# Hybrid decoder layer: positions added to rows in compression, last norm's statistics on ScalarE, block choice in nine pieces, first mix tile's low weights last

## What was changed

Five edits. (1) The positions are added by VectorE to the rows that the compression reads; the one-column matmuls and the bias go, and GpSimd's shifted copies take every second row. (2) The block choice is spread over units, and the mask is turned three units and placed two units earlier. (3) The mix's first tile takes its low weights after all other terms. (4) In the last norm ScalarE takes mean and variance by accumulating copies, VectorE does both remaining passes, GpSimd does none. (5) GpSimd splits the first chunk's rows before it issues its first DMAs.

```diff
@@ SyncE
             sp.wait_ge(S["sp_made"], 7 * NCH)
+            sp.dma_start(pe2[:, :, :], a["cmp_pe"]).then_inc(S["pe_in"], 16)
             sp.dma_start(w2[:, :, :, :], a["cmp_w2"]).then_inc(S["cw_in"], 16)
-            sp.dma_start(pe2[:, :, :], a["cmp_pe"]).then_inc(S["cw_in"], 16)
@@ TensorE, compression
             for n, src in enumerate((VC2, KC2)):
-                pe.wait_ge(S["shifted"], 2 + n)
                 if n:
+                    pe.wait_ge(S["cw_in"], 32)
...
                 for m in range(2):
-                    ps = bank[2 * n + m]
-                    for s in range(16):
-                        pe.matmul(ps[:, 0:NCMP], w1[n][:, s, m * P:(m + 1) * P],
-                                  src[:, 2 * s:2 * s + 16 * (NCMP - 1) + 1:16], start=(s == 0), stop=(s == 15))
-                for m in range(2):
-                    pe.wait_ge(S["cw_in"], 48)
-                    for s in range(16):
-                        mm = pe.matmul(bank[4 + 2 * n + m][:, 0:1], w1[n][:, s, m * P:(m + 1) * P],
-                                       pe2[:, n, s:s + 1], start=(s == 0), stop=(s == 15))
+                    for k in range(16):
+                        if m == 0 and k % 8 == 0:
+                            pe.wait_ge(S["pe_added"], 2 * n + 1 + k // 8)
+                        s = (k + 8) % 16
+                        at = 2 * s + s // 8
+                        mm = pe.matmul(bank[2 * n + m][:, 0:NCMP], w1[n][:, s, m * P:(m + 1) * P],
+                                       src[:, at:at + 16 * (NCMP - 1) + 1:16], start=(k == 0), stop=(k == 15))
                     mm.then_inc(S["ch_made"], 1)
...
-            pe.wait_ge(S["e_made"], 3)
+            pe.wait_ge(S["e_made"], 2)
@@ TensorE, attention
-                    if i >= 8 and n + 2 == first_slc[i]:
+                    if i >= 8 and n + 2 == first_slc[i] - 3:
                         turn_mask(i)
@@ TensorE, mix(t)
+                if t == 0:
+                    for m in range(2):
+                        for k in range(KD):
+                            if m == 0:
+                                pe.wait_ge(S["wh_made"], k + 1)
+                            pe.matmul(into(m), y_high[0][:, k, :], w_high[:, k, cols(m)], start=(k == 0), stop=False)
+                            pe.matmul(into(m), low[:, k, :], w_high[:, k, cols(m)], start=False, stop=False)
+                    for m in range(2):
+                        for k in range(KD):
+                            if m == 0:
+                                pe.wait_ge(S["wl_made"], k + 1)
+                            mm = pe.matmul(into(m), y_high[0][:, k, :], w_low[k // 4][:, k % 4, cols(m)],
+                                           start=False, stop=(k == KD - 1))
...
@@ ScalarE, compression
-                    act.activation(hbias[:, 2 * n + m:2 * n + m + 1], bank[4 + 2 * n + m][:, 0:1], ACT.Copy
-                                   ).then_inc(S["cd_step"], 1)
-                    act.wait_ge(S["cd_step"], 2 * n + m + 1)
-                    act.activation(hT[n][:, m, 0:NCMP], bank[2 * n + m][:, 0:NCMP], ACT.Silu,
-                                   bias=hbias[:, 2 * n + m:2 * n + m + 1]).then_inc(S["ch_out"], 1)
+                    act.activation(hT[n][:, m, 0:NCMP], bank[2 * n + m][:, 0:NCMP], ACT.Silu).then_inc(S["ch_out"], 1)
@@ ScalarE, last norm
+            def mean(t):
+                act.wait_ge(S[f"x6_in{t}"], 16)
...
+                act.activation(junk[2 * (t % 2)], x6[t], ACT.Copy, scale=-1.0 / D, accum_out=b6[t][:, 12:13]).then_inc(S["s6_in"], 1)
             def deviation(t):
                 act.wait_ge(S["s6_in"], t + 1)
-                act.activation(b6[t][:, 14:15], b6[t][:, 13:14], ACT.Sqrt, bias=C(C_EPS2, 1)).then_inc(S["s6_out"], 1)
-
-            def divide(t):
-                act.wait_ge(S["c6"], t + 1)
-                act.wait_ge(S["fin6"], t + 1)
-                act.activation(x6[t], x6[t], ACT.Copy, scale=b6[t][:, 15:16]).then_inc(S["n6"], 1)
...
+                act.activation(junk[2 * (t % 2) + 1], x6[t], ACT.Square, bias=b6[t][:, 12:13], accum_out=b6[t][:, 13:14]
+                               ).then_inc(S["v6"], 1)
+                act.wait_ge(S["v6"], t + 1)
+                act.activation(b6[t][:, 14:15], b6[t][:, 13:14], ACT.Sqrt, scale=1.0 / D, bias=C(C_EPS2, 1)
+                               ).then_inc(S["s6_out"], 1)
@@ VectorE, compression
+            def add_positions(n, rows):
+                ve.wait_ge(S["pe_in"], 16)
+                ve.wait_ge(S["shifted"], 2 + n)
+                pairs = rows.rearrange("p (b j two) -> p b j two", j=8, two=2)
+                for half in (1, 0):
+                    ve.tensor_tensor(pairs[:, :, :, half], pairs[:, :, :, 0],
+                                     pe2[:, n, None, 8 * half:8 * half + 8].to_broadcast((P, P, 8)), ALU.add
+                                     ).then_inc(S["pe_added"], 1)
...
                 q = step(ve.reciprocal(sd, sd))
                 need(q)
+                if c == NCH - 1:
+                    add_positions(0, VC2)
                 for n in range(2):
                     ve.tensor_tensor(yT[:, 2 + n, cols], yT[:, 2 + n, cols], sd, ALU.mult).then_inc(S["zed"], 1)
...
+            add_positions(1, KC2)
@@ VectorE, attention: sums and importance, cut in nine, at cmp_at[i] + 0, 1, 2, 4, 5, 6, 7, 8
-                    if i >= 8 and n + 2 == first_slc[i]:
+                    if i >= 8 and n + 2 == first_slc[i] - 2:
                         rows_of_mask(i)
...
                     if n == cmp_at[i]:
                         sums(i)
+                    if n == cmp_at[i] + 1:
+                        shares(i)
                     if n == cmp_at[i] + 2:
-                        importance(i)
+                        over_heads(i)
+                    if n == cmp_at[i] + 4:
+                        over_blocks(i)
+                    if n == cmp_at[i] + 5:
+                        forced(i)
+                    if n == cmp_at[i] + 6:
+                        best_eight(imp[0], imp[1])
+                    if n == cmp_at[i] + 7:
+                        best_eight(imp[1], imp[0])
+                    if n == cmp_at[i] + 8:
+                        mask_of_rest(i)
@@ VectorE, last norm
-            def statistics(t):
...
-                step(ve.bn_stats(st[:, 0:6], x6[t][:, 0:512]))
-                q = step(ve.bn_stats(st[:, 6:12], x6[t][:, 512:1024]))
-                need(q)
-                ve.bn_aggr(st[:, 12:14], st[:, 0:12]).then_inc(S["s6_in"], 1)
...
+            for t in range(NT):
+                st = b6[t]
                 ve.wait_ge(S["s6_out"], t + 1)
                 ve.reciprocal(st[:, 15:16], st[:, 14:15]).then_inc(S["fin6"], 1)
+                ve.scalar_tensor_tensor(x6[t], x6[t], st[:, 12:13], ln2_g, ALU.add, ALU.mult).then_inc(S["c6"], 1)
+                ve.wait_ge(S["c6"], t + 1)
+                ve.wait_ge(S["fin6"], t + 1)
+                ve.scalar_tensor_tensor(x6[t], x6[t], st[:, 15:16], ln2_b, ALU.mult, ALU.add).then_inc(S["p6"], 1)
@@ GpSimd
+            low_x(0)
             po.dma_start(consts, a["consts"]).then_inc(S["const_in"], 16)
...
-            for c in range(NCH):
+            for c in range(1, NCH):
                 low_x(c)
...
-            po.tensor_copy(VC2[0:64, :], KC2[64:128, :]).then_inc(S["shifted"], 1)
-            po.tensor_copy(VC2[64:128, 0:SEQ - 1], KC2[64:128, 1:SEQ]).then_inc(S["shifted"], 1)
+            po.tensor_copy(VC2[0:64, 0:SEQ:2], KC2[64:128, 0:SEQ:2]).then_inc(S["shifted"], 1)
+            po.tensor_copy(VC2[64:128, 0:SEQ:2], KC2[64:128, 1:SEQ:2]).then_inc(S["shifted"], 1)
             po.wait_ge(S["shifted"], 2)
-            po.tensor_copy(KC2[64:128, 0:SEQ - 1], KC2[0:64, 1:SEQ]).then_inc(S["shifted"], 1)
+            po.tensor_copy(KC2[64:128, 0:SEQ:2], KC2[0:64, 1:SEQ:2]).then_inc(S["shifted"], 1)
...
-            po.wait_ge(S["l2_in"], 32)
-            for t in range(NT):
-                po.wait_ge(S["n6"], t + 1)
-                po.tensor_tensor(x6[t], x6[t], ln2_b, ALU.add).then_inc(S["p6"], 1)
```

More of the change, by code:

```diff
@@ L309, in hybrid_layer @@
         hT = [carve(2, P) for _ in range(2)]
-        hbias = carve(4)
         kct = carve(2, P)
@@ L379, in hybrid_layer @@
         ln2_g, ln2_b = carve(D), carve(D)
+        junk = [carve(D, at=SLOT4 + 16 * NT + n * D) for n in range(4)]
         b6 = [carve(16, at=SLOT4 + 16 * n) for n in range(NT)]
@@ L391, in hybrid_layer @@
                   "xr_in0", "xr_in1", "g_in0", "g_in1", "y_added", "y_free", "idx_made", "idx_y_made", "hot_made", "idx_sum", "idx_ready", "out6", "c6", "p6",
-                  "mk_in", "yb_done", "cw0_in", "cw_in", "k_high", "k_low", "shifted", "ch_made", "ch_out",
+                  "mk_in", "yb_done", "cw0_in", "cw_in", "k_high", "k_low", "shifted", "pe_in", "pe_added", "ch_made", "ch_out",
                   "cc_made", "cc_out", "s_made", "max_made", "prob_made", "t_made", "pt_made", "o_made",
```

(88 more changed lines are left out.)

## The program it belongs to

```python
def compress_blocks(kv, pe, w1, w2):                 # blocks of 32 rows, stride 16, 64 wide
    idx = jnp.arange(n_cmp)[:, None] * 16 + jnp.arange(32)[None, :]
    blocks = kv[:, idx] + pe
    hid = jax.nn.silu(blocks.reshape(b_, n_cmp, 32 * 64) @ w1)
    return hid @ w2

# attention of 128 queries at a time (16 tiles), 4 heads, 3 branches
imp = jnp.einsum('bqhn,nj->bqj', p_cmp, overlap)     # p_cmp: softmax over 127 compressed keys
imp = jnp.where(forced[None], FORCE, imp)
imp = jnp.where((slc_start[None, :] <= tpos[:, None])[None], imp, NEG)
_, sel = lax.top_k(imp, 16)                          # 16 of 32 key blocks
...
mix = jnp.concatenate([y_a, y_b, y_c, y_d], axis=-1) @ w_out
x = layer_norm(DN_ALPHA * x + mix, ln1_g, ln1_b)
x = layer_norm(DN_ALPHA * x + moe_ffn(x, ...), ln2_g, ln2_b)    # x: 2048 x 1024, float32
```

## Where the time went without the edit

| | |
|---|---|
| median of 3 runs | 2111.04 us (2110.59 to 2114.72) |
| profiled execution: time, span | 2113.32 us, 2111.5 us |
| TensorE busy | 1890.1 us (90%) |
| VectorE busy | 1317.1 us (62%) |
| ScalarE busy | 662.0 us (31%) |
| GpSimd busy | 613.3 us (29%) |
| chain that ended last | PE 77%, DVE 13%, DMA 3%, POOL 3%, ACT 2% |
| stages by the trace | compression 462 to 516 us, attention to 999, mix to about 1225, experts to 2047, last norm to 2111 |

### Profiler output for the unedited kernel

How to read it: one execution, slowest core, us unless ns; L and a number is a source line. 1 busy time by engine, 2 the same in 40 slices (tenths; PEclk the granted TensorE clock), 3 DMA queues, 4 the chain that set the end, 5 groups by cost and what they waited for, 6 DMA issues and landing times.

```text
span 2111.5 us, 30449 instructions
## 1 busy us (share of the span) xinstructions
PE 1890.1 (90%) x10248; PEld 1596.2 (76%) x10249; DVE 1317.1 (62%) x2033; ACT 662.0 (31%) x1353; POOL 613.3 (29%) x460
## 2 busy tenths in 40 slices
PE   6979999989999999998999947987999999999950
PEld 5758888869888888887788846876788888888840
DVE  1887787862667777776644456889854443444018
ACT  2222212213454444445211132322233333333323
POOL 1020202010121212111211103663455555555429
PEclk9999999997999999999999968998999999999975
DMA  6846465541000000001333352787655455554346
GB/s 233 298 162 214 166 221 170 179 159 52 1 1 1 1 1 1 1 1 59 103 111 119 110 199 85 254 321 281 200 184 176 110 179 178 179 179 139 79 114 244
DMA packets 61857, 288.66 MB, mean 137 GB/s; under 512 B 6944, under 2 KB 7072, under 8 KB 55104
## 3 DMA queue, kind: packets, MB, share of 16 engines
q1 hardware_dynamic: 44832, 225.86, 29.3%
q0 software_dynamic: 16928, 61.52, 12.3%
HBM read 223.39 MB, written 63.96 MB: 136 GB/s over the span
## 4 chain that ended last, share of the span: by engine, by line
PE 77%; DVE 13%; DMA 3%; POOL 3%; ACT 2%; issue 1%; SPq 0%; POOLq 0%; DVEq 0%; ACTq 0%
PE bank L841 18%; PE bank L860 9%; PE bank L770 8%; PE bank L716 7%; PE bank L587 5%; PE bank L588 5%; PE bank L593 5%; PE bank L677 5%; PE bank L697 4%; DVE at L1674 4%; POOL at L1860 2%; DVE at L1707 2%; PE bank L827 1%; PE bank L548 1%; PE bank L787 1%; PE bank L629 1%
## 5 line engine op out<-in xcount | busy, mean ns | idle before, releaser
L841 PE MATMUL bank<-at,at 128*128 x1920 | 462.7, 397 | 26.4 <-DVE at L1674 21.7
L841 PEld LDWEIGHTS bank<-at,at 128*128 128x128 f32 x1920 | 364.4, 192 | 103.3 <-issue 27.7
L1707 DVE CAST at<-at 128x1024 fp32r<-128x1024 f32 x176 | 124.0, 765 | 271.3 <-DMA at<-in_w_exp 271.3
L1674 DVE TENSOR_TENSOR at<-at,at 128x1024 fp32r<-128x1024 f32 x192 | 278.5, 1512 | 1.8
L860 PE MATMUL bank<-at,at 128*128 x960 | 226.8, 392 | 5.1 <-POOL at L1821 5.1
L587 PE MATMUL bank<-at,at 128*128 128x512 f32 x512 | 209.5, 409 | 7.6 <-DVE at L1244 7.6
L860 PEld LDWEIGHTS bank<-at,at 128*128 128x128 f32 x960 | 182.0, 190 | 43.4 <-issue 5.4
L716 PE MATMUL bank<-at,at 128*128 128x65 f32 x1648 | 212.3, 272 | 0.0
L1442 DVE COPY at<-bank 128x512 f32<-128x512 f32 (+1 forms) x211 | 142.9, 677 | 108.9 <-PE bank L697 108.9
L716 PEld LDWEIGHTS bank<-at,at 128*128 128x128 f32 x1648 | 205.8, 196 | 0.1
L593 PE MATMUL bank<-at,at 128*128 128x512 f32 x512 | 201.6, 394 | 4.1 <-POOL at L1747 4.1
(11 more groups left out here) (264 smaller groups left out, 2629.6 us busy)
## 6 DMA issues: line engine op xcount, KB each, us to landing
at<-in_w_exp SPq DMA_DIRECT2D x48, 2048.0 KB, 9.7
at<-w_in_parts SPq DMA_DIRECT2D x96, 512.0 KB, 3.3
w_in_parts<-at SPq DMA_DIRECT2D x32, 512.0 KB, 4.6
at<-in_xT SPq DMA_DIRECT2D x8, 1024.0 KB, 6.2
at<-in_w_in SPq DMA_DIRECT2D x32, 256.0 KB, 3.8
at<-in_x SPq DMA_DIRECT2D x16, 512.0 KB, 3.6
x_rows<-at POOLq DMA_DIRECT2D x16, 512.0 KB, 3.8
sum_rows<-at POOLq DMA_DIRECT2D x16, 512.0 KB, 3.8
```

The costliest lines, as they stand in the source:

```text
L841: mm = pe.matmul(ps[:], x_[:, k, :], part(slot, at + k * DE, DE), start=(k == 0 and n == 0), stop=(k == KD - 1 and n == 2))
L1674: ins = ve.tensor_tensor(w_parts[:, s, k:k + D], w_in_slot[s][:, k:k + D], w_parts[:, s, WT_N + k:WT_N + k + D].bitcast(F32), ALU.subtract)
L1707: ins = ve.tensor_copy(w_parts[:, s, WT_N + k:WT_N + k + D], w_in_slot[s][:, k:k + D])
```

## On the chip

The kernel now needs 3.3% less time.

The changed kernel takes 2046.3 us (median of 4 runs, 2043.24 to 2047.22) where the kernel before took 2112.88 us beside it: ratio 0.9671, 95% interval 0.9652 to 0.9689, some 67 us less.

What follows compares the result with a forecast made beforehand. Each of five stages had its own limit, among them TensorE in compression and attention and ScalarE in the last norm. Gains of 20 + 11 + 4 + 1.5 + 10 = 46.5 us gave 2064.5 us, range 2053 to 2077.

Steps and rivals of the forecast that it cites:

- the failed step: Attention: TensorE's 17.0 us wait for exps perhaps halves, its 8.0 us wait for mask rows nearly vanishes; gain 11 us.
- Compression: Compression stage, bound by TensorE: one-column matmuls of some 22 us go, waits and later second weights cost some; gain 20 us.
- Start: Start of the kernel: the earlier split of the first rows is worth 1.5 us by less DMA traffic.
- First mix tile: Mix's first tile: 9 matmuls instead of 27 follow the last low weight, at 0.24 us each; gain 4 us.
- Last norm: Last norm: ScalarE paces at 2.75 us a tile instead of GpSimd's 3.2; 7 us plus 3 behind the last tile, 10 us.
- The way to a slower end: Last norm: ScalarE table loads between Square and Sqrt add 41 us; with doubled passes (37 us) and no attention gain, about 2143 us.

## Review

### Why the prediction missed: the attention was worth three times its estimate

The kernel became 66.6 us faster (2112.88 to 2046.3 us), where 46.5 were forecast. Most stages came out near their estimates; one term, the attention, was badly sized.

**Attention, the failed step.** In the attention a unit's scores go through VectorE (maximum) and ScalarE (exp) before TensorE transposes them. The prediction said that TensorE's waits for these exps (17.0 us) would only halve, since pieces of 1 us still exceed what VectorE has left in a unit, that those for mask rows (8.0 us) would nearly vanish, and that no more was to be gained: 11 us. These two terms alone add up to some 16.5, and no row accounts for the difference; even so the forecast would have stayed 13 us above the measured time. Measured: 32.5 us, the largest part of the whole gain and the main cause of the miss. They are 19.5 us of TensorE's idle time and 13.0 of its busy time. The main cause of the gain is the cutting of VectorE's two uninterrupted runs of block choice into eight pieces: with the two runs alone put back the attention was 22.1 us longer. Both halves of the step were wrong.
First, a piece longer than VectorE's slack of one unit (0.5 us by the trace) does not stop TensorE for the excess. An exp normally ends about 0.95 us before the transpose that needs it (one over at 838.15, its transpose at 839.09), so a run of VectorE is nearly hidden up to about that length and made up over the next units. With the eight pieces joined into four runs of 1.05 to 1.6 us the attention took 455.8 us instead of 449.6. With the old runs of 2.7 and 2.4 us put back it took 471.7, and with only the second of them 465.9. The work was the same in all of these; what differed was the length of one uninterrupted run.
Second, the waits were not the whole price. In the eight tiles that choose blocks TensorE's idle time fell by 19.4 us and its busy time by 11.2. Of the latter 9.8 lie in four tiles whose granted clock (its share of 2.4 GHz) had been 0.94 to 0.96 and was 1.00 after. The prediction had no term for this. How much of a stop comes back as lower clock differs from run to run: one execution with one stop of some 1.2 us a tile lost about 5 us of clock in a single tile, another with two stops a tile (up to 1.5 us) held 1.00 in every tile but one.
The early placing of the mask is the smaller part: with it alone put back the wait for mask rows was 8.0 us again and the attention 7.1 us longer, 2.7 of which were clock in tiles that it doesn't touch. With both edits put back the attention was 29.6 us longer. That is 3 more than 22.1 and 4.4 together; a lower clock in six tiles of that run (0.95 to 0.98) is the likely cause, which no run isolates. The remaining 2.9 of the 32.5 us come back with neither edit, and 2.0 of them are the clock of the first tile.

**Compression, close.** The one-column matmuls were to give back about 22 us and did: the stage behind its first product went from 54.0 to 31.0 us. The later second weights were to cost 1 us and cost nothing; the first product did wait for the addition of positions (5.6 us of waiting against 4.1 before).

**Start, right in direction, too small.** Less traffic ahead of the first weights was taken as 1.5 us. The first product of split rows started 5.1 us earlier, at 18.9 instead of 24.0 us; with GpSimd's first transfers put back ahead of its split it started at 25.6. By the first compression product 3.1 us were left, some 1.5 of the difference being the wait for the positions.

**First mix tile, close.** 4 us forecast, 3.0 measured: nine matmuls instead of 27 follow the last low weight. They took 3.4 us, 0.37 each where 0.24 was taken, the granted clock being 0.66 in that stretch, behind three stops of 0.6 to 1.1 us for VectorE's low parts; it had been 1.00 for the 27 of before.

**Last norm, the sum right by compensation and the pacing engine wrong.** ScalarE was to set the pace at 2.75 us a tile, with VectorE at 2.5. The chain of after runs through VectorE instead: 0.07 us of reciprocal, passes of 1.19 and 1.28 and 0.03 between them, 2.58 us a tile, while ScalarE needs 2.50 and runs ahead. The tiles of before stood 3.29 us apart, not 3.2. So the pace gave about 10.1 us where 7 were forecast, and the shorter way behind the last tile 1.9 where 3 were; the way to the first tile's reciprocal got 1.7 us longer, for which there was no term. The stage gave 10.3 us for the forecast 10, by luck in its parts.
The way to a slower end, a table load at each change between Square and Sqrt, did not happen: there is one load of 1.28 us for the whole stage. (The 2143 us named for it keep the attention's 11 us, although the attention was to gain nothing there; without them it is 2154.) By the Trainium skill's page "ScalarE: Activation LUTs", section "Table sets: the hidden batching unit", cheap functions such as copy are in every set; the trace agrees for Copy, which runs ahead of and behind that load. It shows the same for Square.
Before, VectorE's centring pass took 1.88 us while GpSimd's addition ran and 1.23 for the first two tiles, begun ahead of it, and GpSimd's addition took 3.33 us, but 2.33 for the last tile, begun behind VectorE's last pass. So GpSimd's pace of before was in part time spent waiting for VectorE. With GpSimd out of the stage the same kind of pass takes 1.27. The Trainium skill's page "SBUF — State Buffer", section "SBUF: two separate sides", has an operation of VectorE with two inputs in SBUF and a GpSimd operation that reads SBUF block each other; the trace agrees with these numbers.

### What to carry to other kernels

In a pipeline over units, measure how long before its use a result is ready (here about 0.95 us), and cut side work on the helping engine into runs shorter than that. The same side work cost 22.1 us here in runs of 2.7 and 2.4 us, and 6.2 in runs of 1.05 to 1.6, against small pieces spread over units in which the engine has slack. When stops of TensorE are priced, add to the idle time the busy time that a lower granted clock stretches, and give that part a wide range. Products of one column are not small in time: here 22 us of them stood beside 28 us of real ones.

### What the runs showed of the hardware

- In the stretches of one-column matmuls the granted clock fell to 0.50 (1.2 GHz) although TensorE was busy without a gap, and the weight loads there lasted 0.33 us instead of 0.19.
- ScalarE's accumulating pass is two instructions, 1.04 us for 128x1024 and a read of the accumulator of 0.19, and the next pass starts before that read is over, so a tile with two of them (the second 1.13 us) and a square root of 0.29 takes 2.50 us.
- Beside each other, a VectorE pass over two inputs and a GpSimd addition of the same size took 1.88 and 3.33 us; apart they took 1.23 and 2.33.
- Six pieces of background traffic (1.7 MB) issued by GpSimd in the first 5 us delayed 2.6 MB of rows and weights issued by SyncE at the same time by 3 to 4 us.
- The granted clock in the attention's first tile was 0.50 in three of eight traces (the kernel before, the one with the mask late, the one with the first transfers back) and 1.00 in the other five, though the last two of the three have the same compression as those five. With the tile behind it, it is worth 2 to 3 us, and what decides it stays open.
